# Differential attention logits: half the keys of both maps per step, products alternating between the two row halves of the array

**Trace summary.** How to read it: one execution, slowest core, us unless ns; L and a number is a source line. 1 busy time by engine, 2 the same in 40 slices (tenths; PEclk the granted TensorE clock), 3 DMA queues, 4 the chain that set the end, 5 groups by cost and what they waited for, 6 DMA issues and landing times.

```text
span 675.3 us, 11123 instructions; the slowest of 8 cores (666.7 to 675.3 us)
## 1 busy us (share of the span) xinstructions
PE 622.8 (92%) x4378; PEld 571.8 (85%) x4378; DVE 295.5 (44%) x632; ACT 235.1 (35%) x515; POOL 235.4 (35%) x228
## 2 busy tenths in 40 slices
PE   0378999999998998999999999899999999999995
PEld 0378898788897987889999888789999999999993
DVE  4888311555455326677751111135343423333333
ACT  3343103433332216566541111122244124444443
POOL 2753432422135066776734400131100030545442
PEclk9988999999998999999999999899999999999998
DMA  8255126311001023111002132777669999999000
GB/s 269 59 150 201 32 65 204 139 38 54 4 1 63 1 70 122 32 52 44 32 1 63 49 108 94 151 256 237 206 169 327 330 329 330 345 322 319 1 1 31
DMA packets 25731, 89.50 MB, mean 133 GB/s; under 512 B 2968, under 2 KB 3992, under 8 KB 25680
## 3 DMA queue, kind: packets, MB, share of 16 engines
q1 hardware_dynamic: 25680, 88.80, 41.2%
HBM read 88.24 MB, written 0.54 MB: 131 GB/s over the span
## 4 chain that ended last, share of the span: by engine, by line
PE 84%; DVE 7%; DMA 2%; ACT 2%; issue 2%; POOL 1%; SPq 0%; DVEq 0%; ACTq 0%; POOLq 0%
PE ps L1465 26%; PE ps L393 18%; PE ps L395 17%; PE ps L394 17%; DVE xr L1360 3%; DMA da_lg<-in_flip 1%; PE ps L1553 1%; PE ps L1563 1%; DMA xr<-in_x 1%; DVE sb_e L1293 1%; POOL W L730 1%; PE ps L1708 1%; PE ps L1609 1%; DVE hT L1367 1%; DVE hg_e L1194 0%
## 5 line engine op out<-in xcount | busy, mean ns | idle before, releaser
L393 PE MATMUL ps<-W,hT 128*128 128x256 f32 x384 | 114.5, 298 | 21.1 <-DVE hT L1367 20.9
L394 PE MATMUL ps<-W,hT 128*128 128x256 f32 x384 | 111.6, 291 | 0.0
L395 PE MATMUL ps<-W,hT 128*128 128x256 f32 x384 | 111.5, 290 | 0.0
L393 PEld LDWEIGHTS ps<-W,hT 128*128 128x128 f32 x384 | 76.6, 199 | 23.3 <-issue 22.9
L393 PE MATMUL ps<-hT,W 128*128 128x512 f32 x192 | 77.1, 402 | 0.0
L394 PEld LDWEIGHTS ps<-W,hT 128*128 128x128 f32 x384 | 76.1, 198 | 0.4 <-issue 0.2
L395 PE MATMUL ps<-hT,W 128*128 128x512 f32 x192 | 76.1, 396 | 0.0
L394 PE MATMUL ps<-hT,W 128*128 128x512 f32 x192 | 76.0, 396 | 0.0
L395 PEld LDWEIGHTS ps<-W,hT 128*128 128x128 f32 x384 | 75.6, 197 | 0.0
L720 POOL TENSOR_SCALAR W<-raw 128x1024 fp32r<-128x1024 f32 x22 | 23.7, 1079 | 123.6 <-PE ps L395 105.2
L1465 PEld LDWEIGHTS ps<-h_own,raw 128*128 128x128 f32 x480 | 56.7, 192 | 3.7 <-issue 3.2
(11 more groups left out here) (306 smaller groups left out, 1340.8 us busy)
## 6 DMA issues: line engine op xcount, KB each, us to landing
raw<-in_weights SPq DMA_DIRECT2D x82, 512.0 KB, 9.0
raw_w<-in_weights SPq DMA_DIRECT2D x35, 512.0 KB, 9.7
raw_k<-in_weights SPq DMA_DIRECT2D x23, 512.0 KB, 13.1
xr<-in_x SPq DMA_DIRECT2D x8, 512.0 KB, 6.0
raw_a<-in_weights SPq DMA_DIRECT2D x8, 512.0 KB, 13.0
da_bias<-bias_rows SPq DMA_DIRECT2D x4, 448.0 KB, 9.5
raw_v<-in_weights SPq DMA_DIRECT2D x2, 512.0 KB, 13.1
sb_mask_raw<-in_sb_masks SPq DMA_DIRECT2D x1, 580.0 KB, 5.7
```

The costliest lines, as they stand in the source:

```text
L393: eng.matmul(out, a_hi, b_hi, start=start, stop=False, skip_group_check=True)
L394: eng.matmul(out, a_hi, b_lo, start=False, stop=False, skip_group_check=True)
L395: return eng.matmul(out, a_lo, b_hi, start=False, stop=stop, skip_group_check=True)
```

**Starting point.**

| what | before |
|---|---|
| time, median of 3 runs | 675.82 us (675.66 to 679.7) |
| profiled execution: its own time, span of its slowest core | 677.19 us, 675.3 us |
| spans of the eight cores | 666.7 to 675.3 us |
| TensorE busy (products) | 622.8 us, 92% of the span |
| VectorE, ScalarE, GpSimd busy | 295.5, 235.1, 235.4 us |
| TensorE's share of the chain that ended last | 84% |
| HBM read | 88.24 MB |

**Computes.**

```python
logits = jnp.einsum('bhmqd,bhmkd->bhmqk', qb, kh) * DA_DH ** -0.5 + bias   # m: the two maps
logits = jnp.where(dist >= 0, logits, -jnp.inf)
p = jax.nn.softmax(logits, axis=-1)
w = p[:, :, 0] - lam_full * p[:, :, 1]
return jnp.einsum('bhqk,bhkd->bhqd', w, vh)
```

**Change tried.** A step does the first or second half `h` of the keys for both maps. The six products alternate between the maps, that is between rows 0 to 63 and rows 64 to 127 of the array; map 0 goes to bank 4 and map 1 to bank 5. VectorE makes two passes over 512 columns each, into one maximum per map and half, and joins the halves before it negates them. The counts of `lg_ok` follow.

```diff
             def negate_max(u):
-                dve.wait_ge(s["lg_ok"], 1 + 2 * u + 2)
+                dve.wait_ge(s["lg_ok"], 1 + 4 * u + 4)
+                dve.tensor_tensor(mx, half_mx[:, 0], half_mx[:, 1], ALU.max).then_inc(s["mx_ok"], 1)
+                dve.wait_ge(s["mx_ok"], u + 1)
                 dve.tensor_scalar(nm, mx, -1.0, None, ALU.mult).then_inc(s["nm_ok"], 1)
...
                 elif kind == "da_logits":          # VectorE
-                    u, i = args
-                    dve.wait_ge(s["lg_ps"], 1 + 2 * u + i + 1)
+                    u, h = args
+                    cols = slice(HALF * h, HALF * (h + 1))
+                    dve.wait_ge(s["lg_ps"], 1 + 2 * u + h + 1)
...
-                    dve.tensor_tensor_reduce(lg[:, i], T0[:], bias[:, u % 2], 1.0, 3 * CAUSAL, ALU.add, ALU.max,
-                                             mx[:, i:i + 1]).then_inc(s["lg_ok"], 1)
-                    if i == 1:
+                    for i in range(2):
+                        dve.tensor_tensor_reduce(lg[:, i, cols], bank(4 + i), bias[:, u % 2, cols], 1.0, 3 * CAUSAL, ALU.add,
+                                                 ALU.max, half_mx[:, h, i:i + 1]).then_inc(s["lg_ok"], 1)
+                    if h == 1:
                         negate_max(u)
...
                 elif kind == "da_logits":          # TensorE
-                    u, i = args
-                    pe.wait_ge(s["lg_ok"], 1 + 2 * u + i)
-                    rows = slice(DH * i, DH * (i + 1))
-                    for h in range(2):
-                        cols = slice(HALF * h, HALF * (h + 1))
-                        mm = product(pe, T0[:, cols], da_q[rows, u, 0, OWN], da_q[rows, u, 1, OWN], keys(u)[rows, 0, cols],
-                                     keys(u)[rows, 1, cols], True, True)
+                    u, h = args
+                    pe.wait_ge(s["lg_ok"], 1 + 4 * u + 2 * h)
+                    cols = slice(HALF * h, HALF * (h + 1))
+                    for q_part, k_part in ((0, 0), (0, 1), (1, 0)):
+                        for i in range(2):
+                            rows = slice(DH * i, DH * (i + 1))
+                            mm = pe.matmul(bank(4 + i), da_q[rows, u, q_part, OWN], keys(u)[rows, k_part, cols],
+                                           start=q_part == k_part, stop=q_part == 1, skip_group_check=True)
                     mm.then_inc(s["lg_ps"], 1)
```

More of the change, by code:

```diff
@@ L422 @@
 mask_ok z_ok zc_ok cap_ok e_ok l_ok sp_ok sp_hi sp_lo tri_ok rest_ok sarg_ok w_ok w_hi w_lo pv_ok so_hi
-row_ps row_ok rows_out lam_step flip_ps bias_own pad_ok lg_ps lg_ok nm_ok p_ok comb_ok w_ready
+row_ps row_ok rows_out lam_step flip_ps bias_own pad_ok lg_ps lg_ok mx_ok nm_ok p_ok comb_ok w_ready
 halo_turned halo_copied halo_sum halo_hi halo_lo halo_put da_turned wT_hi wT_lo da_pv da_o
@@ L459, in program @@
         ss3, r3 = small[:, 46:48], small[:, 48:49]
+        half_mx = small[:, 49:53].rearrange("p (h i) -> p h i", h=2)
         hmx, hnm, hsm, hrs, hsgn = (small[0:16, 41 + i:42 + i] for i in range(5))
@@ L646, in load_bias @@
                 if u >= 2:
-                    sp.wait_ge(s["lg_ok"], 1 + 2 * (u - 1))
+                    sp.wait_ge(s["lg_ok"], 1 + 4 * (u - 1))
                 src = bias_rows[u, 2:2 + PAST]
@@ L1431, in _ @@
                         dve.wait_ge(s["flip_ps"], 1)
-                    if i == 0:
+                    if h == 0:
                         at_least(dve, s["da_turned"], u)
-                    dve.tensor_tensor_reduce(lg[:, i], T0[:], bias[:, u % 2], 1.0, 3 * CAUSAL, ALU.add, ALU.max,
-                                             mx[:, i:i + 1]).then_inc(s["lg_ok"], 1)
-                    if i == 1:
+                    for i in range(2):
+                        dve.tensor_tensor_reduce(lg[:, i, cols], bank(4 + i), bias[:, u % 2, cols], 1.0, 3 * CAUSAL, ALU.add,
+                                                 ALU.max, half_mx[:, h, i:i + 1]).then_inc(s["lg_ok"], 1)
+                    if h == 1:
                         negate_max(u)
@@ L1666, in _ @@
                     if n == 2:
-                        pe.wait_ge(s["lg_ok"], 1 + 2 * HEADS)
+                        pe.wait_ge(s["lg_ok"], 1 + 4 * HEADS)
                     sq_b = fin_tiles(args[0])[1]
```

**Estimate beforehand.** TensorE was taken to bound the kernel from the logits stage to the end. Eight steps saving 0.70 us give at most 5.6 us, of which 4.8 was taken: likeliest 671.0 us, range 669.3 to 675.8.

**After the run.** Run time went down by 0.62%.

| what | after |
|---|---|
| time, median of 15 runs | 673.03 us; 676.52 us for the kernel before, 15 runs beside them |
| ratio to the kernel before | 0.9938, 95% interval 0.9919 to 0.9958 (4.2 us less; 2.8 to 5.5) |
| profiled execution: its own time, span of its slowest core | 671.15 us, 669.2 us |
| spans of the eight cores | 661.3 to 669.2 us |
| TensorE busy (products) | 615.1 us, 92% of the span |

Three of the 15 runs after fell in the chip's slow state (690.64, 745.59 and 748.92 us, cores of one die at a lower granted clock); the ratio, here and in the experiments, leaves such runs out, the median does not.

The account below looks back on a forecast made before the run.

Parts of the forecast that it names:

- Time from TensorE reaches the end: From 503 us on, TensorE waits little (longest 2.5 us in total, none on DMA), so time saved at the logits shortens the kernel.
- Three pairs per step, 0.70 us saved in each: Logits steps, 446 to 503 us: row halves run side by side, 0.57 us in place of 1.27; eight steps give at most 5.6.
- discount: Logits pairs: a second product one weight load late loses 0.12 us a pair, 3 us in all; 4.8 us taken of 5.6.
- VectorE's added work is off the path: Logits maxima: two passes and a join add a few tenths of a us per step, harmless since exponentials are asked for later.
- The way to the other side: Logits products: halves do not overlap and each alternation exposes 0.12 us of loading on 48 products, 5.8 us more: 681.6 us.

**Why the prediction was right, and which step of it failed.**

**The main cause.** The kernel got faster, to 0.9938 of before (interval 0.9919 to 0.9958), because TensorE runs the products of rows 0 to 63 beside those of rows 64 to 127: a step of six products takes 0.90 us in place of 1.60, and there are eight of them. With both products of each pair on rows 0 to 63 and all else as in the change, the step took 1.57 us and the kernel 1.0001 of before. "TensorEngine Tiling (Array Packing)" of the Trainium skill says under Key Properties that tiles of the array can load weights and multiply in parallel; the pairs, which start 1 to 19 ns apart, agree.

**Time from TensorE reaches the end: right.** The prediction read this from TensorE's waits behind the stage (the attention steps from the first logits product to the norm), 2.5 us in total for the longest and none on a DMA, and from DMA engines that are done 50 us before the end. Both are as before, and the stage's mean gain of 4.8 us lies inside the 2.8 to 5.5 us by which the kernel's time fell. The stage shows the gain more sharply than that time does: ahead of it the cores take 438.2 to 446.0 us before and 438.3 to 445.0 after, behind it 152.5 to 154.1 and 152.5 to 154.7, in stretches that the change does not touch.

**Three pairs per step, 0.70 us saved in each: right, nearly to the full.** The prediction allowed for a second product of a pair that starts one weight load late, 0.12 us a pair, and so took 4.8 of 5.6 us. That discount was wrong in kind: the pairs start 1 to 19 ns apart, and the eight steps save 5.5 us (12.70 to 7.16). That the forecast of 671.0 us came near was luck in this part: a loss on another path, of which it had set one part at nothing and not seen the other, had about the size of the discount. (It also counted from 675.82 us, the median of three runs; beside the 15 runs after, the kernel before took 676.52.)

**VectorE's added work is off the path: this step failed.** The prediction put VectorE's extra work at a few tenths of a microsecond per step and argued that it costs nothing, because the exponentials are asked for several products later. The size was right: VectorE's passes, join and negation take 1.72 us in place of 1.43. But behind the exponentials of the third head ScalarE has 4.5 us of table loads and sigmoid (1.28, 1.94, 1.28) and then the copy of `da_o` that releases TensorE's next transposition, and this chain had nothing to spare. The kernel before, core 7:

```profile
493.71 0.28 ACT L1080 ACTIVATE da_o<-ps 128x130 f32<-128x130 f32 x1
...
493.80 0.39 PE L1465 MATMUL ps<-h_own,raw 128*128 128x130 f32 x2
...
494.13 0.30 PE L1708 MATMUL ps<-ident,da_lg 128*128 128x128 f32 x1
```

The changed kernel, core 1:

```profile
488.87 0.28 ACT L1081 ACTIVATE da_o<-ps 128x130 f32<-128x130 f32 x1
...
489.29 0.30 PE L1714 MATMUL ps<-ident,da_lg 128*128 128x128 f32 x1 [0.23 <-ACT da_o L1081]
```

The transposition starts 0.14 us after the copy ends, before and after, on all eight cores, whether TensorE waits 0.2 or 2.2 us: that is the time of handing over and no reserve. Before, it already started 0.22 us after the gate product ahead of it, where the second head's transposition started 0.11 us after, so it was already waiting by about 0.1 us, which the profile does not list as a wait. With VectorE 0.29 us later it starts 0.50 us after, 0.28 more, on the cores where nothing else holds it up.

**The larger part of the loss was not in the prediction at all: a collision.** While VectorE joins and negates the maxima, GpSimd may be adding the next head's bias, which takes it 2.1 us. In the kernel before, that addition had ended 0.1 to 1.7 us ahead of the third head's negation on all eight cores; on core 7:

```profile
483.76 2.11 POOL L736 TENSOR_TENSOR da_bias<-da_bias,da_pad 128x896 f32<-128x896 f32 x1 [9.40 <-DMA da_bias<-bias_rows]
...
486.57 0.17 DVE L1310 TENSOR_SCALAR small<-small 128x2 f32<-128x2 f32 x1
```

In the changed kernel the two can meet, and then the small operation ends only with GpSimd's: the join took 2.07 us in place of 0.16 on core 5. This costs TensorE waits of up to 2.2 us, on other cores in other executions, since the addition starts when the bias has come by DMA. A shorter stage is not needed for it: with both products of a pair on the same rows, two cores collided too (joins of 1.56 and 1.38 us). Nor does every collision cost: on core 5 of the changed kernel the second head's join was held for 1.82 us, and no wait of TensorE follows. With GpSimd's addition put behind the negation all eight cores take 70.1 us for the stage, against 70.1 to 72.1 as changed and 75.4 before. So the account is, in means over the cores, 5.54 us saved by the pairs, 0.28 lost to VectorE's longer way and 0.45 to the collision (70.56 against 70.11), which leaves the 4.8 us that the stage gave. "SBUF — State Buffer" of the Trainium skill, under Who interferes with whom, says that VectorE's operations with two inputs in SBUF contend with GpSimd's reads, that `tensor_scalar` can, in its modes that use two ports, and that `tensor_reduce` does not. The runs agree on all three: 2.07 us for the maximum of two operands; and with the join as a reduction, 0.16 us for it and 1.91 us (in place of 0.17) for the negation behind it, both beside the same addition. That shared ports are the reason is the page's statement; the runs show only which operations were held.

**The way to the other side**, exposed weight loads at each alternation (681.6 us), did not come about: from pair to pair it is 0.23 us, as from product to product before, so the loads of both halves fit into that time.

**What stays open.** Whether the two halves could write one PSUM bank was not tried. "TensorEngine Tiling (Array Packing)" of the Trainium skill says under PSUM Pressure that different row tiles cannot access the same bank at once; no run here shows it. Whether VectorE's 0.28 us goes if the sigmoid is asked for at another place was not tried either.

**What to carry to other kernels.**

Where products contract over 64 rows, put independent ones on opposite row halves and close together in the program. Here they also wrote different banks, and whether they must was not tried. Strict alternation was not needed within a step, and the gain was nearly the whole of one product of each pair. Before work is added to an engine that is mostly idle, follow the chain behind it to TensorE and compare starts there, not only the listed waits: an added 0.29 us was small by its length and on the path by its place, in a chain for which the profile listed no wait. Small VectorE operations that gate another engine should not stand beside a long GpSimd operation; a wait that puts GpSimd's work behind them cost nothing in the stage here and made all cores alike.

**What was not expected of the hardware.**

With the three products of one map listed ahead of the three of the other, the step took 0.91 us, hardly more than alternating (0.90), and the starts still come in pairs, 3 to 25 ns apart on all cores. The records do not say which product a start belongs to; but with all products on rows 0 to 63 the starts lay 0.23 us apart, so a pair has one product of each half, and some of map 1 start ahead of products of map 0 that the program lists earlier. "TensorE: Matmul & The Clock Gate" of the Trainium skill, in Part 3, says that products start and end strictly in program order; read in this way, this trace shows otherwise for starts, and the measurement decides.

A tiny VectorE operation can be held for nearly the whole length of a GpSimd operation: 2.07 us, beside one of 2.08, for a maximum with 2 results per partition.

The price of a wait is not its length alone. With the join as a reduction, TensorE idled 2.0 us on core 6; then the granted clock stood at 0.50 of full speed (1.2 GHz) from 488 to 490 us, and the 20 gate products behind the transposition took 4.05 us in place of 2.40. In the changed kernel core 5 idled 2.2 us at the same place and its granted clock stayed at 1.00 (2.4 GHz). What decides between the two was not looked into.
